# A light first expert gets its own program ahead of the loop over items, with the second half of the token gather in its second quarter

## Chip, cores and metric

The kernel runs on one core of one Trainium2 chip. The metric is the device time of one execution in microseconds (us), taken as the median of several runs.

## What is computed

One inference step of a two-layer decoder for a prompt of 256 tokens and eight sample sequences of four tokens, 288 tokens in all, in float32 with a width of 1024. Layer 0 mixes attention and a recurrent state and has a dense feed-forward part. Layer 1 has a pooling mixer and then a mixture of experts, which is all that matters here:

```python
def moe_ffn(h, router_w, router_b, wg, wu, wd):
    logits = jnp.einsum('btd,de->bte', h, router_w).astype(f32) + router_b
    top_v, top_i = lax.top_k(logits, TOP_K)          # 2 of 8
    gates = jax.nn.softmax(top_v, axis=-1)
    combine = jnp.einsum('btk,btke->bte', gates, jax.nn.one_hot(top_i, N_EXPERTS, dtype=f32))
    y = jnp.zeros(h.shape, f32)
    for e in range(N_EXPERTS):
        y = y + combine[..., e:e + 1] * swiglu(h, wg[e], wu[e], wd[e]).astype(f32)
    return y.astype(h.dtype)
```

Each expert has a gate and an up matrix of 1024 x 3584 and a down matrix of 3584 x 1024, some 44 MB together. 288 tokens with two experts each make 576 rows to compute.

## The kernel before

Every engine runs a program of its own; they meet at semaphores. After the router, the kernel counts the tokens of each expert and gives each of the 576 (token, expert) rows a column, sorted by expert.

**The gather.** `moe_gather` brings the tokens into that order by matmuls: for each of eight channel groups `c` of 128, three blocks of tokens (128, 128 and 32) times a one-hot matrix `hot` of 288 columns, accumulated in PSUM bank `c`. It has two parts: part 0 makes columns 0 to 287 of `xall`, part 1 columns 288 to 575. ScalarE copies the banks of even `c` into `xall` and VectorE those of odd `c` (`gathered`), counted by the semaphores `all_act` and `all_dve`; each of the two reaches 4 after part 0 and 8 after part 1. Part 1 waits for its banks to be copied out.

**The plan.** `moe_plan` on VectorE sorts the experts into items, one word for each in `plan`. Expert 0 always comes first. An item is a heavy expert (over 64 tokens; `held`, and `many` for 176 columns in place of 144), a light expert (up to 64 tokens; `light`), or a pair of both. Each engine reads the word with `slot_of_plan` (a load from SBUF to a register and some register arithmetic) in a loop `Fori(0, ITEMS)`; items without work are skipped. An expert is done in four rounds (quarters of its hidden width), and in a pair every round does the heavy expert's quarter (`heavy_round`) and then the light one's (`light_round`). `by_kind` holds the heavy code twice, for 176 and for 144 columns, so the light code stands behind two heavy bodies.

**A light round** on TensorE: the first part of the hidden width (`hidden(0)`: gate and up for 512 columns, into banks 0 and 1), most of the second part, `turn(0)` (a transpose through the identity, which waits for VectorE's product), the rest of the second part, `down(0)`, `turn(1)`, `down(1)` into bank 2. Then VectorE copies or adds the sum into `sum_few`, which raises `moe_act` to 5 per round. ScalarE does the silu and copies out the turned values. The tokens of an item are put into `xe_few` and `xe` by ScalarE (`take_tokens`), which raises `xe_ready` by 2.

**The weights.** Each quarter has six tiles (gate, up and down, each in a part of 512 and one of 384 hidden columns: 2 MB or 1.5 MB). There is one buffer for each of the six. SyncE issues the loads in program order in `moe_round`, and a load waits until TensorE is done with the same tile of the round before. Expert 0's first quarter is loaded ahead, as soon as the buffers are free of the dense layer's weights.

**The order around the change before it.** VectorE: numbering, one-hot matrix of part 0, the plan (L1064 writes it), one-hot matrix of part 1 (L1094, L985, L986), copies of part 0 (L1098), row numbers (`moe_rows`, L1069 to L1087), copies of part 1, zeros for banks 4 to 7 (L1104), items. ScalarE: copies of part 0 (L969), tokens of item 0 (L753, L758), copies of part 1, items. TensorE: both parts of the gather, then the loop over items, which takes item 0 like the others. All matmuls are recorded under the helper of L1131; a float32 matmul makes two records.

Of the kernel before, what the change touches and what calls it, by code (L numbers as in the profile page):

```python
# [14 lines left out]
P = 128  # L15
# [269 lines left out]
def build_program(nc, a, y_p, y_s, k_p, k_s, v_p, v_s, lf_p, lf_s, st_p, st_s, sh_p, sh_s, pool_p, pool_s):  # L285

    ctx = ExitStack()
    with ctx:
# [332 lines left out]
        def moe_gather(pe, mm):  # L621

            B = banks.tiles
            for part in range(2):
                for blk, (_, w) in enumerate(BLK):
                    pe.wait_ge(s("hot_ready"), 3 * part + blk + 1)
                    for c in range(DC):
                        if part and blk == 0:
                            pe.wait_ge(s("all_dve" if c % 2 else "all_act"), c // 2 + 1)
                        last = mm(B[c][:, 0:N], htok[0:w, blk, P * c:P * (c + 1)], hot[0:w, part, blk, :], blk == 0, blk == 2)  # L630
                        if blk == 2:
                            last.then_inc(s("gather_mm"), 1)
                        elif part == 0 and blk == 0 and c < 4:
                            last.then_inc(s(("moe_down", "moe_turn", "moe_gate", "moe_up")[c]), 2)

        def light_round(pe, mm, R):

# [135 lines left out]
        def scalar_heavy(act, R, k):  # L773

            B = banks.tiles
            for p in range(4):
# [2 lines left out]
                act.wait_ge(*after("moe_act", 5 * R + (-2, 0, 1, 2)[p]))  # L779
                act.activation(sg[:, p % 2, 0:w], B[2 * (p % 2)][:, 0:w], ACT.Silu).then_inc(s("moe_silu"), 3 if p == 3 else 1)  # L780

        def scalar_items(act):

            B = banks.tiles
            with act.Fori(0, ITEMS) as i:
                held, many, light, both, x, heavy = slot_of_plan(act, i)

                def sums_out(k):
                    for j in range(2):
                        act.wait_ge(s("moe_acc"), 3 * R + 1 + j)  # L790
                        act.activation(outT[:, 2 * j:2 * j + 2, 0:k], B[ACC + j][:, 0:2 * k].rearrange("p (c q) -> p c q", c=2),
                                       ACT.Copy).then_inc(s("out_act"), 1)

                def rows_copied(k):
                    act.wait_ge(*after("rows_out", 32 * x))
                    act.wait_ge(s("moe_rows"), 4 * heavy + 1)
                    act.activation(yrow[:, 0, 0:512], B[0][:, :], ACT.Copy)
                    act.wait_ge(s("moe_rows"), 4 * heavy + 3)
                    act.activation(yrow[0:k - P, 1, 0:512], B[2][0:k - P, :], ACT.Copy).then_inc(s("out_act"), 1)

                def rows_stored(k):
                    act.dma_start(slab[bass.ds(row, P), :], yrow[:, 0, :]).then_inc(s("rows_out"), 16)
                    act.dma_start(slab[bass.ds(row + P, k - P), :], yrow[0:k - P, 1, :]).then_inc(s("rows_out"), 16)

                with act.If(held + light > 0):
                    with act.Fori(0, ROUNDS) as r:
                        first = act.snap(ROUNDS * x + r, min_val=0, max_val=ROUNDS * ITEMS)
                        R = act.snap(first + r * both, min_val=0, max_val=ROUNDS * ITEMS)
                        with act.If(held > 0):
                            by_kind(act, many, lambda k: scalar_heavy(act, R, k))  # L810
                            with act.If(r == ROUNDS - 1):
                                by_kind(act, many, sums_out)
                        with act.If(light > 0):
                            scalar_light(act, R + both)
                    done = ROUNDS * x + ROUNDS + ROUNDS * both
                    act.wait_ge(*after("moe_up", 4 * done))
                    take_tokens(act, i + 1)
                    with act.If(held > 0):
                        by_kind(act, many, rows_copied)
                    with act.If(light > 0):  # L820
                        act.wait_ge(*after("rows_out", 32 * x))
                        act.wait_ge(*after("moe_act", 5 * done))
                        act.wait_ge(s("xe_ready"), 2 * i + 4)
                        row = act.value_load(plan[0:1, bass.ds(x + ROW * NPLAN, 1)], min_val=0, max_val=2 * N)
                        for p in range(2):
                            act.dma_start(slab[bass.ds(row, HALF), 512 * p:512 * (p + 1)], sum_few[HALF * p:HALF * (p + 1), :])\
                                .then_inc(s("rows_out"), 16)
                    with act.If(held > 0):
                        act.wait_ge(*after("out_act", 3 * heavy + 3))
                        act.wait_ge(*after("out_dve", 3 * heavy + 3))  # L830
                        act.wait_ge(*after("rows_out", 32 * x + 32 * both))
                        row = act.value_load(plan[0:1, bass.ds(x + both + ROW * NPLAN, 1)], min_val=0, max_val=2 * N)
                        by_kind(act, many, rows_stored)
# [31 lines left out]
        def vector_items(dve):  # L865

            B = banks.tiles
            with dve.Fori(0, ITEMS) as i:
                held, many, light, both, x, heavy = slot_of_plan(dve, i)

# [16 lines left out]
                with dve.If(held + light > 0):  # L887
                    with dve.Fori(0, ROUNDS) as r:
                        first = dve.snap(ROUNDS * x + r, min_val=0, max_val=ROUNDS * ITEMS)
                        R = dve.snap(first + r * both, min_val=0, max_val=ROUNDS * ITEMS)  # L890
                        with dve.If(held > 0):
                            by_kind(dve, many, lambda k: vector_heavy(dve, R, k))
                            with dve.If(r == ROUNDS - 1):
                                by_kind(dve, many, sums_out)
                                dve.wait_ge(*after("out_act", 3 * heavy + 2))
                                for j in range(4):
                                    if j == 2:
                                        dve.wait_ge(*after("out_dve", 3 * heavy + 2))
                                    m = dve.memset(B[ACC + j][:, 0:2 * CAP], 0.0)
                                m.then_inc(s("acc_zero"), 1)  # L900
                        with dve.If(light > 0):
                            vector_light(dve, R + both, r, x)
                    with dve.If(held > 0):
                        by_kind(dve, many, rows_copied)
# [28 lines left out]
        def moe_tensor(pe, mm):  # L933
            pe.wait_ge(s("htok_ready"), 12)
            moe_gather(pe, mm)
            for sem in ("all_act", "all_dve"):
                pe.wait_ge(s(sem), DC)
            pe.wait_ge(*once("planned"))

            with pe.Fori(0, ITEMS) as i:  # L940
                held, many, light, both, x, heavy = slot_of_plan(pe, i)

                with pe.If(held + light > 0):
                    with pe.Fori(0, ROUNDS) as r:
                        first = pe.snap(ROUNDS * x + r, min_val=0, max_val=ROUNDS * ITEMS)
                        pe.wait_ge(s("xe_ready"), 2 * i + 2)
# [10 lines left out]
        def gathered(engine, part, odd):  # L957

            for c in range(odd, DC, 2):
                engine.wait_ge(s("gather_mm"), DC * part + c + 1)  # L960
                yield xall[:, c, N * part:N * (part + 1)], banks.tiles[c][:, 0:N]

        def moe_scalar(act):
            act.activation(small[:, 44:45], ident[:, 0:1], ACT.Silu).then_inc(s("moe_silu"), 2)
            act.activation(small[:, 45:46], ident[:, 0:1], ACT.Copy).then_inc(s("out_act"), 3)
            act.activation(small[:, 46:47], ident[:, 0:1], ACT.Copy).then_inc(s("rows_out"), 32)
            for part in range(2):
                for dst, src in gathered(act, part, 0):
                    act.activation(dst, src, ACT.Copy).then_inc(s("all_act"), 1)  # L969
                if part == 0:  # L970
                    act.wait_ge(s("all_act"), DC // 2)
                    act.wait_ge(s("all_dve"), DC // 2)
                    act.wait_ge(*once("planned"))
                    take_tokens(act, 0)
            act.wait_ge(s("all_act"), DC)
            act.wait_ge(s("all_dve"), DC)
            act.wait_ge(*once("pad_zero"))
            scalar_items(act)

# [109 lines left out]
        def moe_vector(dve, do):  # L1089
# [1 line left out]
            dve.memset(small[:, 32:33], 0.0).then_inc(s("moe_act"), 3)  # L1091
            dve.memset(small[:, 33:34], 0.0).then_inc(s("out_dve"), 3)
            moe_plan(dve, do)
            do(dve.tensor_scalar(slot_hi, slot_at, -float(N), None, ALU.add))  # L1094
            moe_hot(dve, do, 1)
            for part in range(2):
                for dst, src in gathered(dve, part, 1):
                    dve.tensor_copy(dst, src).then_inc(s("all_dve"), 1)  # L1098
                if part == 0:
                    moe_rows(dve, do)  # L1100
            dve.wait_ge(s("all_act"), DC)
            dve.wait_ge(s("all_dve"), DC)
            for i in range(4):
                m = dve.memset(banks.tiles[ACC + i][:, :], 0.0)  # L1104
            m.then_inc(s("acc_zero"), 1)
            vector_items(dve)

        def moe_sync(sp):
# [1806 lines left out]
```

## Time and profile before

| | |
|---|---|
| median of 3 runs | 1809.3 us (1808.19 to 1815.92) |
| profiled execution, its own time | 1808.92 us |
| span of its trace | 1807.0 us |
| TensorE matmul busy | 1656.9 us, 92% of the span |
| VectorE, ScalarE, GpSimd busy | 358.2, 229.8, 90.2 us |
| mean granted TensorE clock | 0.954 |
| moved by DMA | 480.19 MB |

The span runs from the first to the last instruction of the trace. A granted clock of 1.0 is 2.4 GHz, one of 0.5 is 1.2 GHz. In the trace, expert 0 runs from 774 to 875 us, three pairs of a heavy and a light expert from 878 to 1674, the last light expert from 1675 to 1780.

### The profile page before, as it was taken

How to read it: one execution, taken by the hardware profiler on the slowest of the kernel's cores; microseconds unless marked ns; L12 is line 12 of the kernel's file. 1: busy time of each engine (PE TensorE's matmuls, PEld its weight loads, DVE VectorE, ACT ScalarE, POOL GpSimd, SP SyncE). 2: the span in 40 equal slices, each digit the busy share in tenths (PEclk: the TensorE clock that was granted, in tenths of full speed). 3: DMA queues.
4: the chain of work that ended last, by engine and by line, in shares of the span. 5: the costliest groups of instructions: out<-in, count | busy, mean ns of one | idle time of the engine just before them, and what ended most of it. 6: DMA issues, size and time to landing. Idle time of an engine off the chain costs nothing.

```text
span 1807.0 us, 27952 instructions
## 1 busy us (share of the span) xinstructions
PE 1656.9 (92%) x11084; PEld 1213.7 (67%) x11085; DVE 358.2 (20%) x752; ACT 229.8 (13%) x458; POOL 90.2 (5%) x142
## 2 busy tenths in 40 slices
PE   5999799889999998987999999999999999999873
PEld 3677676667777765732778788697779678876321
DVE  2235754520111137510000000100000100001002
ACT  2114333210000013200100000100000100000001
POOL 5000420100000004000000000000000000000001
PEclk8999999799999999888999999999999999999887
DMA  9672234742654377069969879899999999999995
GB/s 339 243 258 94 74 99 107 240 158 93 233 186 140 143 253 257 1 246 387 393 233 342 317 285 337 307 340 363 348 349 377 361 317 355 382 351 346 393 388 193
DMA packets 234962, 480.19 MB, mean 266 GB/s; under 512 B 16319, under 2 KB 90435, under 8 KB 234755
## 3 DMA queue, kind: packets, MB, share of 16 engines
q1 hardware_dynamic: 229259, 470.47, 72.3%
q0 software_dynamic: 4080, 5.44, 1.0%
q10 hardware_dynamic: 1552, 3.28, 0.5%
q8 instruction: 52, 0.85, 0.2%
q14 instruction: 19, 0.16, 0.0%
HBM read 472.13 MB, written 7.38 MB: 265 GB/s over the span
## 4 chain that ended last, share of the span: by engine, by line
PE 80%; DMA 7%; DVE 5%; SPq 3%; issue 2%; ACT 1%; ACTq 0%; DVEq 0%
PE bank L1131 78%; DMA ring<-in_moe_w_up 6%; DMA ring<-in_ada_w 1%; SPq L2824 1%; SPq L2831 1%; SPq L2806 0%; DVE wide L2223 0%; DVE wide L2648 0%; PE bank L737 0%; DMA ring<-in_state_rwkv 0%; DVE wide L2239 0%; DVE ring L2506 0%; PE bank L1325 0%; PE bank L1809 0%; PE bank L659 0%
## 5 line engine op out<-in xcount | busy, mean ns | idle before, releaser
L1131 PE MATMUL bank<-wide,ring 128*128 128x144 f32 (+4 forms) x4560 | 690.7, 318 | 16.5 <-DVE wide L2235 9.3
L1131 PEld LDWEIGHTS bank<-wide,ring 128*128 128x128 f32 (+2 forms) x4560 | 611.8, 184 | 100.4 <-issue 33.9
L1131 PE MATMUL bank<-ring 128*64 128x512 f32 (+4 forms) x1824 | 295.4, 479 | 43.4 <-DMA ring<-in_moe_w_up 30.1
L1131 PE MATMUL bank<-other,ring 128*128 128x144 f32 (+3 forms) x1760 | 269.4, 321 | 0.0
L1131 PEld LDWEIGHTS bank<-other,ring 128*128 128x128 f32 (+1 forms) x1760 | 245.6, 187 | 23.3 <-issue 4.2
L1131 PEld LDWEIGHTS bank<-ring 128*64 128x64 f32 (+2 forms) x1824 | 118.8, 148 | 200.8 <-issue 194.5
L1131 PE MATMUL bank<-ring,other 128*64 128x512 f32 x560 | 128.0, 596 | 8.4 <-ACT other L770 8.4
L843 DVE TENSOR_TENSOR other<-other,bank 64x512 f32<-64x512 f32 (+1 forms) x40 | 24.5, 613 | 435.5 <-ACT other L767 435.5
L1131 PEld LDWEIGHTS bank<-ring,other 128*64 128x64 f32 x560 | 38.4, 137 | 75.4 <-issue 64.3
L861 DVE TENSOR_TENSOR other<-other,bank 128x288 f32<-128x288 f32 (+3 forms) x48 | 20.9, 436 | 342.2 <-PE bank L1131 317.7
L767 ACT ACTIVATE other<-bank 64x512 f32<-64x512 f32 (+1 forms) x40 | 21.6, 540 | 396.2 <-PE bank L1131 396.2
L780 ACT ACTIVATE other<-bank 128x288 f32<-128x288 f32 (+3 forms) x48 | 19.0, 396 | 353.0 <-PE bank L1131 328.8
L1131 PEld LDWEIGHTS bank<-const,other 64*64 64x64 f32 (+3 forms) x424 | 32.6, 155 | 35.9 <-issue 30.9
L1841 ACT ACTIVATE other<-bank 128x512 f32<-128x512 f32 (+6 forms) x71 | 35.3, 527 | 153.1 <-PE bank L1131 129.8
L2785 POOL TENSOR_TENSOR small<-const 128x1 f32<-128x1 f32 x1 | 0.2, 194 | 1051.7 <-DMA expert_rows<-ring 1051.7
L1131 PE MATMUL bank<-ring,silucT 128*32 128x512 f32 x384 | 47.1, 616 | 5.3 <-DMA ring<-in_ada_w 5.3
L2601 DVE TENSOR_TENSOR other<-other,bank 128x288 f32<-128x288 f32 x22 | 10.0, 454 | 163.5 <-PE bank L1131 163.5
L1131 PE MATMUL bank<-const,other 64*64 64x64 f32 (+4 forms) x424 | 40.1, 259 | 0.3
L2122 ACT ACTIVATE other<-bank 128x288 f32<-128x288 f32 x22 | 9.0, 410 | 214.6 <-PE bank L1131 214.6
L1131 PE MATMUL bank<-other 128*128 128x288 f32 (+3 forms) x128 | 31.9, 426 | 2.2 <-DVE wide L1098 1.1
L1131 PE MATMUL bank<-wide,const 128*128 128x288 f32 (+1 forms) x82 | 27.9, 485 | 6.3 <-DVE wide L2239 2.4
L770 ACT ACTIVATE other<-bank 128x256 f32<-128x256 f32 (+1 forms) x40 | 14.3, 356 | 142.5 <-PE bank L659 142.5
(366 smaller groups left out, 871.1 us busy)
## 6 DMA issues: line engine op xcount, KB each, us to landing
ring<-in_moe_w_gate SPq DMA_DIRECT2D x32, 2048.0 KB, 8.8
ring<-in_moe_w_up SPq DMA_DIRECT2D x32, 2048.0 KB, 12.8
ring<-in_moe_w_down SPq DMA_DIRECT2D x32, 2048.0 KB, 16.7
ring<-in_ada_w SPq DMA_DIRECT2D x24, 2048.0 KB, 10.5
ring<-in_moe_w_gate SPq DMA_DIRECT2D x32, 1536.0 KB, 11.6
ring<-in_moe_w_up SPq DMA_DIRECT2D x32, 1536.0 KB, 15.4
ring<-in_moe_w_down SPq DMA_DIRECT2D x32, 1536.0 KB, 16.5
ring<-in_w_in SPq DMA_DIRECT2D x5, 2048.0 KB, 9.0
```

What stands on the lines that cost most here:

```text
L767: act.activation(sg[0:HALF, part, 0:P * n], B[part][HALF:P, 0:P * n], ACT.Silu).then_inc(s("moe_silu"), 2)
L770: act.activation(eaT_few[:, j0:j0 + n, :], B[TURN + part][:, 0:n * HALF].rearrange("p (j q) -> p j q", j=n), ACT.Copy).then_inc(s("moe_sil ...
L780: act.activation(sg[:, p % 2, 0:w], B[2 * (p % 2)][:, 0:w], ACT.Silu).then_inc(s("moe_silu"), 3 if p == 3 else 1)
L843: dve.tensor_tensor(ea[0:HALF, part, 0:P * n], sg[0:HALF, part, 0:P * n], B[part][0:HALF, 0:P * n], ALU.mult)\
L861: dve.tensor_tensor(eaT[:, 2 * p:2 * p + n, 0:k], sg[:, p % 2, 0:n * k].rearrange("p (c q) -> p c q", c=n), B[2 * (p % 2) + 1][:, 0:n * k] ...
L1131: return pe.matmul(out, lhsT, rhs, start=start, stop=stop, skip_group_check=True)
L1841: me.give(act.activation(out, in_, ACT.Copy), sem)
L2122: me.give(act.activation(ffsilu[:, n % 2, :], banks[f"gate{n}"][:, 0:N], ACT.Silu), s("silu_ready"))
L2601: do(TT(ffact[:, i % 2, n % 4, :], ffsilu[:, n % 2, :], banks[f"up{n}"][:, 0:N], ALU.mult), s("act_ready"))
L2785: me.step(pool.tensor_tensor(small[:, 50:51], ident[:, 0:1], ident[:, 0:1], ALU.add), s("pool_chain"))
L2824: return sp.value_load(pages[0:1, NPG * q + j:NPG * q + j + 1], min_val=0, max_val=a["cache_fox_k"].shape[1] - 1)
L2831: sp.dma_start(dst, src).then_inc(s(sem), 16)
```

## The change

If item 0 is light, TensorE runs its four rounds in a program of its own ahead of the loop over items, and the loop skips item 0 (`held + light * i`). `moe_gather` keeps part 0 only. Part 1 is the new `gather_rest`: it goes channel group by channel group, in banks 0 to 3 only, and stands at the start of the second round of that program, behind the wait for the first round's sum (`moe_act` 5). If item 0 is heavy, `gather_rest` runs ahead of the loop instead. ScalarE and VectorE copy the second half at the same places: ahead of the loop if item 0 is heavy, else in round 1 of item 0, for which they test a register in every round. VectorE's one-hot matrix of part 1 and its row numbers move behind the copies of part 0 and the zeros of banks 4 to 7. SyncE's and GpSimd's programs are not changed.

```diff
--- before.py
+++ after.py
@@ -621,17 +621,29 @@
         def moe_gather(pe, mm):
 
             B = banks.tiles
-            for part in range(2):
+            for blk, (_, w) in enumerate(BLK):
+                pe.wait_ge(s("hot_ready"), blk + 1)
+                for c in range(DC):
+                    last = mm(B[c][:, 0:N], htok[0:w, blk, P * c:P * (c + 1)], hot[0:w, 0, blk, :], blk == 0, blk == 2)
+                    if blk == 2:
+                        last.then_inc(s("gather_mm"), 1)
+                    elif blk == 0 and c < 4:
+                        last.then_inc(s(("moe_down", "moe_turn", "moe_gate", "moe_up")[c]), 2)
+
+        def gather_rest(pe, mm, under_first):
+
+            B = banks.tiles
+            if under_first:
+                pe.wait_ge(*after("moe_act", 5))
+            pe.wait_ge(s("hot_ready"), 6)
+            for c in range(DC):
+                if c >= 4:
+                    pe.wait_ge(s("all_dve" if c % 2 else "all_act"), 4 + (c - 4) // 2 + 1)
                 for blk, (_, w) in enumerate(BLK):
-                    pe.wait_ge(s("hot_ready"), 3 * part + blk + 1)
-                    for c in range(DC):
-                        if part and blk == 0:
-                            pe.wait_ge(s("all_dve" if c % 2 else "all_act"), c // 2 + 1)
-                        last = mm(B[c][:, 0:N], htok[0:w, blk, P * c:P * (c + 1)], hot[0:w, part, blk, :], blk == 0, blk == 2)
-                        if blk == 2:
-                            last.then_inc(s("gather_mm"), 1)
-                        elif part == 0 and blk == 0 and c < 4:
-                            last.then_inc(s(("moe_down", "moe_turn", "moe_gate", "moe_up")[c]), 2)
+                    last = mm(B[c % 4][:, 0:N], htok[0:w, blk, P * c:P * (c + 1)], hot[0:w, 1, blk, :], blk == 0, blk == 2)
+                last.then_inc(s("gather_mm"), 1)
+            for sem in ("all_act", "all_dve"):
+                pe.wait_ge(s(sem), DC)
 
         def light_round(pe, mm, R):
 
@@ -779,9 +791,24 @@
                 act.wait_ge(*after("moe_act", 5 * R + (-2, 0, 1, 2)[p]))
                 act.activation(sg[:, p % 2, 0:w], B[2 * (p % 2)][:, 0:w], ACT.Silu).then_inc(s("moe_silu"), 3 if p == 3 else 1)
 
+        def act_rest_copied(act):
+
+            for dst, src in gathered(act, 1, 0):
+                act.activation(dst, src, ACT.Copy).then_inc(s("all_act"), 1)
+            act.wait_ge(s("all_act"), DC)
+            act.wait_ge(s("all_dve"), DC)
+
+        def dve_rest_copied(dve):
+
+            for dst, src in gathered(dve, 1, 1):
+                dve.tensor_copy(dst, src).then_inc(s("all_dve"), 1)
+
         def scalar_items(act):
 
             B = banks.tiles
+            held, _, _, _, _, _ = slot_of_plan(act, 0)
+            with act.If(held > 0):
+                act_rest_copied(act)
             with act.Fori(0, ITEMS) as i:
                 held, many, light, both, x, heavy = slot_of_plan(act, i)
 
@@ -806,6 +833,9 @@
                     with act.Fori(0, ROUNDS) as r:
                         first = act.snap(ROUNDS * x + r, min_val=0, max_val=ROUNDS * ITEMS)
                         R = act.snap(first + r * both, min_val=0, max_val=ROUNDS * ITEMS)
+                        quarter = act.snap(ROUNDS * i + r + ROUNDS * ITEMS * held, min_val=0, max_val=2 * ROUNDS * ITEMS)
+                        with act.If(quarter == 1):
+                            act_rest_copied(act)
                         with act.If(held > 0):
                             by_kind(act, many, lambda k: scalar_heavy(act, R, k))
                             with act.If(r == ROUNDS - 1):
@@ -865,6 +895,9 @@
         def vector_items(dve):
 
             B = banks.tiles
+            held, _, _, _, _, _ = slot_of_plan(dve, 0)
+            with dve.If(held > 0):
+                dve_rest_copied(dve)
             with dve.Fori(0, ITEMS) as i:
                 held, many, light, both, x, heavy = slot_of_plan(dve, i)
 
@@ -888,6 +921,9 @@
                     with dve.Fori(0, ROUNDS) as r:
                         first = dve.snap(ROUNDS * x + r, min_val=0, max_val=ROUNDS * ITEMS)
                         R = dve.snap(first + r * both, min_val=0, max_val=ROUNDS * ITEMS)
+                        quarter = dve.snap(ROUNDS * i + r + ROUNDS * ITEMS * held, min_val=0, max_val=2 * ROUNDS * ITEMS)
+                        with dve.If(quarter == 1):
+                            dve_rest_copied(dve)
                         with dve.If(held > 0):
                             by_kind(dve, many, lambda k: vector_heavy(dve, R, k))
                             with dve.If(r == ROUNDS - 1):
@@ -934,13 +970,23 @@
             pe.wait_ge(s("htok_ready"), 12)
             moe_gather(pe, mm)
             for sem in ("all_act", "all_dve"):
-                pe.wait_ge(s(sem), DC)
+                pe.wait_ge(s(sem), DC // 2)
             pe.wait_ge(*once("planned"))
+
+            held, _, _, _, _, _ = slot_of_plan(pe, 0)
+            with pe.If(held < 1):
+                pe.wait_ge(s("xe_ready"), 2)
+                with pe.Fori(0, ROUNDS) as r:
+                    with pe.If(r == 1):
+                        gather_rest(pe, mm, True)
+                    light_round(pe, mm, r)
+            with pe.Else():
+                gather_rest(pe, mm, False)
 
             with pe.Fori(0, ITEMS) as i:
                 held, many, light, both, x, heavy = slot_of_plan(pe, i)
 
-                with pe.If(held + light > 0):
+                with pe.If(held + light * i > 0):
                     with pe.Fori(0, ROUNDS) as r:
                         first = pe.snap(ROUNDS * x + r, min_val=0, max_val=ROUNDS * ITEMS)
                         pe.wait_ge(s("xe_ready"), 2 * i + 2)
@@ -958,22 +1004,18 @@
 
             for c in range(odd, DC, 2):
                 engine.wait_ge(s("gather_mm"), DC * part + c + 1)
-                yield xall[:, c, N * part:N * (part + 1)], banks.tiles[c][:, 0:N]
+                yield xall[:, c, N * part:N * (part + 1)], banks.tiles[c % 4 if part else c][:, 0:N]
 
         def moe_scalar(act):
             act.activation(small[:, 44:45], ident[:, 0:1], ACT.Silu).then_inc(s("moe_silu"), 2)
             act.activation(small[:, 45:46], ident[:, 0:1], ACT.Copy).then_inc(s("out_act"), 3)
             act.activation(small[:, 46:47], ident[:, 0:1], ACT.Copy).then_inc(s("rows_out"), 32)
-            for part in range(2):
-                for dst, src in gathered(act, part, 0):
-                    act.activation(dst, src, ACT.Copy).then_inc(s("all_act"), 1)
-                if part == 0:
-                    act.wait_ge(s("all_act"), DC // 2)
-                    act.wait_ge(s("all_dve"), DC // 2)
-                    act.wait_ge(*once("planned"))
-                    take_tokens(act, 0)
-            act.wait_ge(s("all_act"), DC)
-            act.wait_ge(s("all_dve"), DC)
+            for dst, src in gathered(act, 0, 0):
+                act.activation(dst, src, ACT.Copy).then_inc(s("all_act"), 1)
+            act.wait_ge(s("all_act"), DC // 2)
+            act.wait_ge(s("all_dve"), DC // 2)
+            act.wait_ge(*once("planned"))
+            take_tokens(act, 0)
             act.wait_ge(*once("pad_zero"))
             scalar_items(act)
 
@@ -1091,18 +1133,16 @@
             dve.memset(small[:, 32:33], 0.0).then_inc(s("moe_act"), 3)
             dve.memset(small[:, 33:34], 0.0).then_inc(s("out_dve"), 3)
             moe_plan(dve, do)
-            do(dve.tensor_scalar(slot_hi, slot_at, -float(N), None, ALU.add))
-            moe_hot(dve, do, 1)
-            for part in range(2):
-                for dst, src in gathered(dve, part, 1):
-                    dve.tensor_copy(dst, src).then_inc(s("all_dve"), 1)
-                if part == 0:
-                    moe_rows(dve, do)
-            dve.wait_ge(s("all_act"), DC)
-            dve.wait_ge(s("all_dve"), DC)
+            for dst, src in gathered(dve, 0, 1):
+                dve.tensor_copy(dst, src).then_inc(s("all_dve"), 1)
+            dve.wait_ge(s("all_act"), DC // 2)
+            dve.wait_ge(s("all_dve"), DC // 2)
             for i in range(4):
                 m = dve.memset(banks.tiles[ACC + i][:, :], 0.0)
             m.then_inc(s("acc_zero"), 1)
+            do(dve.tensor_scalar(slot_hi, slot_at, -float(N), None, ALU.add))
+            moe_hot(dve, do, 1)
+            moe_rows(dve, do)
             vector_items(dve)
 
         def moe_sync(sp):
```

## Rows read from the trace of the kernel before

**Rows 1.** Stretches: length, busy PE, PEld, DVE, ACT, POOL, clock, DMA share, GB/s

```profile
800.00:850.00 50.00, 38.23 (x188) 14.54 (x184) 3.83 (x6) 3.59 (x8) 0.00 (x0) 0.93 1.04 392
...
1500.00:1600.00 100.00, 99.58 (x721) 79.96 (x720) 5.47 (x11) 4.61 (x11) 0.00 (x0) 1.00 0.96 352
```

**Rows 2.** Chain that ended last, 766 to 1676: start us, us, what

```profile
766.66 7.69 issue
774.35 8.85 PE bank L1131 x32
...
796.63 7.11 PE bank L1131 x32
804.17 20.56 DMA ring<-in_moe_w_up
...
853.11 12.91 PE bank L1131 x58
...
876.05 1.60 issue
...
930.98 3.43 issue
...
953.39 64.36 PE bank L1131 x406
...
1170.95 1.41 issue
...
1674.14 1.42 issue
```

**Rows 3.** Timeline, VectorE and ScalarE between plan and first expert

```profile
749.03 0.18 DVE L1064 CAST ring<-low 1x48 int32<-1x48 f32 x1
...
749.94 0.41 ACT L969 ACTIVATE wide<-bank 128x288 f32<-128x288 f32 x1 [0.56 <-PE bank L1131]
...
752.30 1.55 DVE L1098 COPY wide<-bank 128x288 f32<-128x288 f32 x4
...
756.14 0.19 ACT L758 ACTIVATE small<-const 128x1 f32<-128x1 f32 x1
...
757.15 0.16 DVE L1087 TENSOR_TENSOR low<-low 128x3 f32<-128x3 f32 x1
...
767.41 2.11 DVE L1104 MEMSET bank<- 128x512 f32 x4 [0.25 <-DVE wide L1098]
```

**Rows 4.** Timeline, expert 0's first round and the end of its fourth

```profile
774.35 12.68 PE L1131 MATMUL bank<-ring 128*64 128x512 f32 x56 [7.69 <-issue]
...
783.21 0.37 SPq L924 DMA_DIRECT2D ring<-in_moe_w_gate  x1
...
786.96 0.43 PE L1131 MATMUL bank<-const,other 64*128 64x64 f32 x2
...
796.32 0.69 DVE L848 COPY ring<-bank 128x512 f32<-128x512 f32 x1 [5.85 <-PE bank L1131]
...
871.99 2.79 PE L1131 MATMUL bank<-ring,other 128*64 128x512 f32 x12 [0.42 <-ACT other L770]
...
873.68 0.64 ACT L753 ACTIVATE ring<-wide 128x512 f32 x1 [1.74 <-issue]
```

**Rows 5.** Busy time of TensorE alone in stretches: busy us (xrecords), clock, DMA, GB/s

```profile
729.06:754.75 25.69, 23.51 (x124) 0.90 0.00 1
738.32:750.20 11.88, 11.88 (x48) 1.00 0.00 1
752.81:766.66 13.85, 13.85 (x46) 0.84 0.01 1
```

**Rows 6.** DMA queues in 767 to 775, then 950 to 1150: packets, MB, share

```profile
q8 instruction: 2, 0.03, 1.9%
...
DMA packets 29272, 62.91 MB, mean 315 GB/s; under 512 B 560, under 2 KB 12848, under 8 KB 29272
q1 hardware_dynamic: 29272, 62.91, 86.4%
```

## The prediction

> **What bounds the kernel now.** I read the stage windows first. While the first expert runs, the sixteen DMA engines are full and TensorE is not; in the pair items TensorE is above 99% busy in a typical stretch and the DMA engines still follow [rows 1]. So whatever moves the start of the pair items moves the end by as much, and the question is only when TensorE can start item 1.
>
> The chain of waits tells what sets that time now [rows 2]. The second half of the gather ends at 766.66, then come 7.69 us marked "issue", then the first round of expert 0 starts at 774.35. Its first 32 matmul records last 8.85 us; only when they are done are the buffers of gate and up free, and the loads of the second round go out (783.21 in [rows 4]). From there the chain hops from load to load: TensorE resumes on the second round's up weights at 796.63, waits 20.56 us from 804.17 for the third's, and resumes on the fourth's at 853.11. Two steps make 56.48 us, 28.24 each: the first expert is bound by the DMA from the moment that its first matmul phase ends. TensorE starts item 1 at 877.65, 1.60 us after ScalarE's copy of its tokens.
>
> **The change, part by part.** Call T the start of expert 0's first matmul, 774.35 now.
>
> *Earlier start.* The timeline says that expert 0 needs only the first half of the gather [rows 3]: the plan is written at 749.21, ScalarE's last copy of the first half ends at 750.35, and VectorE makes its four copies from 752.30 to 753.85, because it first builds the second half's one-hot matrix (749.21 to 752.30, 3.09 us). The diff puts the copies ahead of it. The last of the four waits for one more matmul group after ScalarE's last one (ScalarE's copies of two groups apart follow at 0.56 + 0.41 = 0.97 us, so 0.48 us later): from 750.42, and with 0.46 us done at 750.9. Today the small ScalarE instruction that releases TensorE, behind the token copy, ends at 756.33, 2.48 us after those copies. So the release comes at 750.9 + 2.48 = 753.4. From such a release to a first matmul in code already run it takes 1.42 us (the light item at 1674.14 [rows 2]); I take 1.3, since the new program has fewer registers to compute. T becomes 754.7: **19.65 us earlier**.
>
> The bound on the other side is the entry now: the second half's copies end at 767.16 (0.25 before the zeros [rows 3]) and the first matmul comes 7.2 us later. In that stretch two packets of 16 KB came on the queue q8, marked "instruction" [rows 6]. I read q8 as TensorE's program: it moves where TensorE reaches code for the first time and not once in 200 us of pair rounds, where every one of the 29272 packets was a weight's. So some 4.7 of those 7.2 us (7.2 less about 2.5 for reading the plan and the 1.42) are spent on fetching code after a long branch over the two heavy bodies. In the new program the branch in the first quarter skips only the 48 matmul records of the gather, and straight code got one packet in 729.06 to 754.75, with 124 records between [rows 5]; so I expect no fetch. If there is one, T is 750.9 + 7.2 = 758.1 and the gain 16.2.
>
> *The gather inside the second quarter.* Its 24 matmuls leave the front and stand before the second round. They take 11.88 us at a granted clock of 1.0, or 13.85 us where half the clock was granted at first [rows 5]; after a busy round I take 11.7. The first round's result is copied 22.66 us after T (796.32 + 0.69 in [rows 4]). Then: gather from T+22.8 to T+34.5, its last copy and the wait for it 0.9, entry 0.3, the second round's first phase 7.1 [rows 2]: T+42.8. Today that phase ends at T+29.4, and as the DMA engines need until about T+37.1 for the second round's weights (28.24 us from 783.2), it is done in time. In the new order they stand idle. The up weights then land 13.42 us after the release (783.21 to 796.63), at T+56.27 in place of T+50.52: **5.75 us lost**, up to 7.9 with the slow gather. No later wait gives it back, since the rounds stay bound by the DMA up to item 1. The banks cost nothing: four copies at 0.97 us a pair follow behind the matmuls. ScalarE and VectorE test a register in every round; they do it while TensorE is in its first phase, 7 us or more, and if that cover were gone it would be some tenths of a us a round.
>
> *VectorE's new order.* Copies until 750.9, four memsets (2.11), the one-hot matrix (3.09), the row numbers (753.85 to 757.31, so 3.46): free at 759.6. It must have multiplied before TensorE's first turn at T+12.6 = 767.3 [rows 4]. Even at an entry of 7.2 us it arrives about when needed. I take 0; bound, 2 us lost.
>
> *Entering the loop later.* TensorE now enters the loop over items after expert 0, not before it. It reads the plan for item 0, branches over the whole body, comes back, reads the plan for item 1 and starts. That long branch goes to code never run. So the fetch that is paid at 767 is not removed but moved behind round 3. The last matmuls there end at T+100.43 (871.99 + 2.79), and the idle time up to 877.65 is 2.87 us, most of it ScalarE's copy (1.74 us of preparation [rows 4], then the copies). Price: the first entry, 7.2, and one more pass through head and end of the loop, 1.5, make 8.7 in place of 2.87: **5.8 us lost**. Bounds: nothing, if the sequencer runs ahead of the matmuls far enough; and with two more fetches of 3.2 us (the first branch from heavy to light shows 3.43 us; from 953.39 a later round runs through the same branch in one piece of 406 records, with some 0.2 us at its joints [rows 2]), 12.2. I take 5.8, as the first entry is the nearest row. The two instructions added elsewhere (a check of the slot ahead of the loop on three engines) lie beside waits and cost nothing.
>
> On this the Trainium skill (Runtime: NRT & Kernel Launch, "Instruction fetch mechanics") says that code is fetched ahead only in sequence, and that a taken branch out of a two-page window waits for a DMA of the target's page. The trace agrees with the first half at 767 and at 931; it does not agree with a window of two pages for TensorE, as no instruction packet is seen in 950 to 1150 although each round there branches over a heavy body. By that rule the branch back to the loop's head and the next page would each be fetched too, and the sum below would be about 1.7 us of gain instead of 8.1.
>
> **The sum.** 19.65 - 5.75 - 5.8 = 8.1 us. The profiled execution took 1808.9 us, 0.4 under the median of the runs shown; against that median of 1809.3 the forecast is 1801.2, rounded to 1801. A measurement of this kernel tells 0.5%, 9.0 us, from no change; the forecast lies just inside.
>
> **Rivals.**
> - *The re-entry hides.* If ScalarE's 2.87 us and the sequencer's lead cover the loop's entry, the loss there is 0 to 1.5: gain 12.4 to 13.9, about 1796. For it: the entry into the other heavy body at 1172, never run before, showed no more than the usual 1.41 us. Against it: 3.43 us at 930.98 [rows 2].
> - *The new program starts no faster.* A fetch at its entry, T = 758.1: gain 4.6, 1804.7.
> - *Several fetches at the re-entry.* Loss 12.2, gain 1.7, 1807.6. For it: two packets at the first entry; against it: the quiet q8 from 950 on.
> - *Slower: the loop's code no longer stays.* If the added program pushes pages of the loop out, each of the 12 pair rounds may pay 3.2 us on its long branch. From the third such stall the gain is gone, from the sixth (8.1 + 9.0 over 3.2) it is slower by over 0.5%; with 12 it is 38 us less 8, near 1839. Against it: the body of the loop has not grown, and the new program is not visited again.
> - *Nothing happens*, if the first expert were held as heavy: the new program would be skipped. The first expert's matmuls are 64 tokens wide in the trace (the 128x512 outputs from 128x64 weights of [rows 4]), so this has next to no chance.
>
> **Numbers.** Forecast 0.49 (gain 5 to 11; about a quarter of it above 9.0), re-entry hidden 0.24, no faster start 0.13, several fetches 0.08, slower 0.04, nothing 0.02. Faster by over 0.5%: 0.24 + 0.13 = 0.37; slower by over 0.5%: 0.05 with mishaps; within 0.5%: 0.58. Range: from the hidden re-entry, 1795, to several fetches, 1808. The likeliest case alone has 1798 to 1804.
>
> **What would show it.** The first 64-row matmul some 20 us earlier, near 755; 48 matmul records with 288 columns between the first and the second round, 12 us long; a gap of some 6 us in the DMA engines' share after the second round's loads; "issue" of 7 to 10 us on TensorE before item 1, with a q8 packet in it. Wrong, if expert 0's rounds are no longer 28.2 us apart, if pair rounds show new gaps, or if item 1 starts under 865 or over 873.

## The result, and the profile after

The changed kernel is slower: 1814.75 us in the median of 20 runs against 1809.69 us in 20 runs of the kernel before, a ratio of 1.0024 with a 95% interval of 1.0016 to 1.0033 (the two medians alone give 1.0028). The forecast was 1801 us in a range of 1795 to 1808: the time went the other way, and past the range. The profiled execution has a span of 1811.9 us against 1807.0, 4.9 us more.

The chain of waits of the changed kernel (start us, us, what) answers to [rows 2]:

```profile
716.86 7.92 PE bank L1171 x48
...
752.94 12.84 PE bank L1171 x58
...
775.46 14.85 PE bank L1171 x48
790.79 0.67 issue
791.46 7.11 PE bank L1171 x32
...
812.16 7.11 PE bank L1171 x32
819.70 21.71 DMA ring<-in_moe_w_up
841.55 12.91 PE bank L1171 x58
...
864.50 7.61 issue
872.11 52.04 PE bank L1171 x336
...
1165.47 8.88 issue
1174.34 55.08 PE bank L1171 x394
...
1427.49 54.34 PE bank L1171 x394
```

The router's matmuls start at 716.86, against 718.31 in the trace before; stretches ahead of it do not depend on the change, and this start varies by itself, from 713.25 to 720.96 us in the traces of the runs below. Measured from there, the two traces differ mainly in four places:

| stretch | before | after | difference |
|---|---|---|---|
| start of the router's matmuls | 718.31 | 716.86 | -1.45 |
| from there to expert 0's first matmul, T | 56.04 | 36.08 | -19.96 |
| from T to the fourth round | 78.76 | 88.61 | +9.85 |
| from the fourth round to item 1 | 24.54 | 30.56 | +6.02 |
| idle at the entry into the second pair | 1.41 | 8.88 | +7.47 |
| the rest (second and third pair 0.74 and 1.67, last light item 0.57) | | | +2.97 |

Their sum is +4.9 us. The early start came as forecast, the gather's new place and the loop's entry ate 15.87 of its 19.96 us, and then a stall appeared 293 us after item 1's start, where the change alters no instruction. In that stretch TensorE does nothing at all (TensorE's columns are the first two after the length):

```profile
1165.47:1174.34 8.87, 0.00 (x0) 0.00 (x1) 0.00 (x0) 0.00 (x0) 0.00 (x0) 0.70 1.05 385
```

No engine is busy, and the DMA engines are full. The next item's work is the first heavy expert of up to 144 tokens (128x144 matmuls), so TensorE enters the second heavy body, which was never run before. The queue view of 1166 to 1175 shows what came in:

```profile
q8 instruction: 3, 0.05, 3.3%
```

These are three packets of TensorE's program, two between 1166.5 and 1167.5 and one just ahead of the first matmul. In the kernel before, the same entry took 1.41 us [rows 2], and no instruction packet came in 1171 to 1175.

### The profile page after: what moved, and what is told of

It reads as the page before. It is cut to its first block, busy times and chain, and to the rows that moved or that the text cites. A ratio compares the mean times of both kernels' runs of the same rounds, so it can differ in the third digit from the quotient of the medians.

```text
span 1811.9 us, 27973 instructions
## 1 busy us (share of the span) xinstructions
PE 1654.2 (91%) x11084; PEld 1211.2 (67%) x11085; DVE 358.2 (20%) x752; ACT 230.4 (13%) x458; POOL 90.4 (5%) x142
## 4 chain that ended last, share of the span: by engine, by line
PE 80%; DMA 6%; DVE 5%; SPq 4%; issue 3%; ACT 1%; ACTq 1%; DVEq 0%
PE bank L1171 78%; DMA ring<-in_moe_w_up 5%; SPq L2864 1%; SPq L2871 1%; SPq L2846 1%; SPq L2856 1%; DMA ring<-in_w_in 1%; DVE wide L2263 0%; DVE wide L2688 0%; PE bank L749 0%; PE bank L1365 0%; DMA ring<-in_state_rwkv 0%; DVE wide L2279 0%; DVE ring L2546 0%; PE bank L671 0%
```

## Experiments

Each of the seven changed programs was also timed beside the kernel before on its chip; ratios are to that kernel. The first three and the fifth have ten runs, the others four or five.

**The gather in the third round.**

```diff
-                pe.wait_ge(*after("moe_act", 5))
+                pe.wait_ge(*after("moe_act", 10))
...
-                        with act.If(quarter == 1):
+                        with act.If(quarter == 2):
...
-                    with pe.If(r == 1):
+                    with pe.If(r == 2):
```

(and the same on VectorE)

> The changed kernel with the second half of the gather in the third round of expert 0 instead of the second. Theory (the gather's cost is the hole that it leaves in the DMA engines): TensorE waits some 6 us for weights ahead of the third round anyway, so the release of the buffers comes at about the time when the engines run out; the fourth round starts 79 to 81 us after the first instead of 88.6, and the time falls by 8 to 9 us against the changed kernel. Rival (the gather's 14.8 us cost TensorE's time wherever they stand): fourth round 88 us after the first, no change.

Measured: 1806.13 us, ratio 0.9994 (0.9984 to 1.0004), 0.30% under the changed kernel's 1.0024. Chain and timeline of this run:

```profile
756.25 12.84 PE bank L1171 x58
...
800.62 14.85 PE bank L1171 x48
...
860.17 7.83 issue
...
1160.80 8.85 issue
```

```profile
837.21 7.09 PE L1171 MATMUL bank<-ring 128*64 128x512 f32 x32 [0.50 <-DMA ring<-in_moe_w_up]
```

The gather takes the same 14.85 us, but the fourth round starts at 837.21, 80.96 us after T, in place of 88.61: 7.65 us back. What the gather cost is a hole in the DMA engines, whose share and GB/s are the last two columns here, first of the changed kernel, then of this run:

```profile
791.50:799.50 8.00, 8.00 (x40) 3.42 (x42) 0.00 (x0) 0.59 (x1) 0.00 (x0) 1.00 0.01 3
```

```profile
822.50:825.50 3.00, 3.00 (x20) 1.44 (x18) 0.61 (x1) 0.59 (x1) 0.00 (x0) 1.00 0.33 80
```

Eight us without transfers have become some two, so the hole makes 6 of the 7.65 us. Both stalls outside expert 0 stay (7.83 and 8.85 us). The rival, 88 us and no change, is out; but the time fell by 5.4 us (the 0.30%), not by the expected 8 to 9.

**No branch over item 0.**

```diff
-            with pe.Fori(0, ITEMS) as i:
+            with pe.Fori(0, ITEMS) as n:
+                i = pe.snap(n + lone, min_val=0, max_val=ITEMS)
...
-                with pe.If(held + light * i > 0):
+                with pe.If(held + light > 0):
```

(`lone` is item 0's `light`)

> The changed kernel with TensorE's loop starting at item 1 where item 0 was light, so that no iteration branches over the whole body. Theory (the 7.6 us before item 1 are the fetch of code behind that long branch): the idle time there falls to 3 us or less, the time by 5 to 6 us. Rival (it is the first entry into the heavy code, or ScalarE's token copy, which stays): 6 us or more stay. The 8.9 us before the second pair stay in both, as the loop's code moves by two instructions only.

Measured: 1808.31 us, ratio 0.9997 (0.9988 to 1.0007). Its chain:

```profile
868.44 1.57 issue
870.01 53.38 PE bank L1172 x336
...
1163.61 9.25 issue
```

The idle time before item 1 falls from 7.61 to 1.57 us, 6.0 us, and item 1 starts as soon after ScalarE's copy as in the kernel before (1.60 us, [rows 2]). No packet of TensorE's program came from 817 to 881 us. So those 6 us were the skipped iteration with its branch to code never run, and neither the heavy code's first entry nor the token copy. The stall at the second pair stays, as both sides expected. By the ratios the time fell by 0.27%, 4.9 us, a little less than the 5 to 6 us of the theory.

**The changed kernel with the loop moved to its old place in a block of 256 instructions.** In straight code one packet of program came for 124 matmul records (729.06 to 754.75, [rows 5]) and 123 weight loads; from that I estimate that a packet is a block of 256 instructions. TensorE's loop stands 323 instructions further on in the changed kernel, which is 67 in a block; 189 more make it 512, two whole blocks.

```diff
             with pe.Else():
                 gather_rest(pe, mm, False)
+                for _ in range(378):
+                    pe.wait_ge(s("hot_ready"), 6)
```

> The changed kernel with 189 instructions in TensorE's branch that never runs, so that the loop over items stands at the same place in a block of 256 instructions as in the kernel before. Theory (the 8.9 us before the second pair come from where the loop's code lies against the fetch blocks): they fall to 1.4 us as before, the time by 7 us; the 7.6 us before item 1 stay. Rival (they come from the first program having taken room, wherever the loop lies): 8.9 us stay.

Measured: 1806.12 us, ratio 0.9989 (0.9975 to 1.0002). Its chain:

```profile
812.77 7.11 PE bank L1173 x32
...
841.00 13.76 PE bank L1173 x58
...
864.80 13.79 issue
878.59 52.78 PE bank L1173 x336
...
1171.40 1.45 issue
1172.85 54.34 PE bank L1173 x394
```

The entry into the second pair is back at 1.45 us, from 8.88, by instructions that never run. But the entry into item 1 grew from 7.61 to 13.79 us, which neither theory had: the branch now also jumps over the padding, and four packets of program came in place of two, the last of them at item 1's first matmul. So in the profile the gain is 2.3 us (span 1809.6), while by the ratios it is 0.35%, 6.3 us, near the 7 us of the theory. The profiled execution, 1811.49 us, is one of the three slowest of the ten (1802.44 to 1812.12): its rows show where the stalls went, not what the padding is worth.

**The kernel before with its loop moved to the changed kernel's place.**

```diff
             pe.wait_ge(*once("planned"))
+            _, _, _, _, ahead, _ = slot_of_plan(pe, 0)
+            with pe.If(ahead > 14):
+                for _ in range(121):
+                    pe.wait_ge(s("hot_ready"), 6)
```

> The kernel before with 67 instructions of TensorE more ahead of the loop, most of them branched over, so that its loop stands in a block as in the changed kernel. Nothing else is changed. Theory (place in the fetch blocks): the entry into the second pair takes 8 to 9 us instead of 1.4, and the time is 7 us longer, plus about 1 us for the added check at the loop's entry. Rival (the changed kernel's first program is the cause): 1.4 us there, at most 1 us longer.

Measured: 1820.25 us, ratio 1.0071 (1.0054 to 1.0087), the slowest of all. Its chain:

```profile
764.67 9.01 issue
773.68 9.95 PE bank L1135 x32
...
825.15 9.82 PE bank L1135 x32
...
853.39 13.55 PE bank L1135 x58
...
1171.13 8.91 issue
1180.05 55.38 PE bank L1135 x394
```

This kernel has neither a first program nor a moved gather, and yet it has the changed kernel's stall, 8.91 us, at the same entry. The check ahead of the loop adds 1.3 us to the first entry (9.01 for 7.69 [rows 2]). Stall and check make 8.8 us, as the theory had it; the time grew by 0.71%, 12.8 us, and the other 4 us lie in small pieces all over the trace that no run explains. With the run before it, the cause of the 7.5 us is shown from both sides: it is the place of the loop's code, and not the first program.

**Another order of the gather.**

```diff
-            for c in range(DC):
...
+            for half in range(2):
                 for blk, (_, w) in enumerate(BLK):
...
+                    for c in range(4 * half, 4 * half + 4):
```

> The changed kernel with the second half of the gather in another order: for the four channel groups in the four banks first all matmuls of one block of tokens, then of the next, instead of all three blocks of one channel group. Theory (changing between weights of 128 and of 32 rows twice for each channel group costs 0.39 us each time): the gather's 48 matmul records take 12.0 to 12.6 us instead of 14.8, the hole in the DMA engines and the time shrink by 2.3 to 2.8 us. Rival (the 14.8 us are the price of accumulating in one bank three times in a row, or of the waits for copies): less than 1 us.

Measured: 1812.48 us, ratio 1.0017 (1.0006 to 1.0027). Its chain:

```profile
776.80 12.50 PE bank L1173 x48
...
810.90 7.11 PE bank L1173 x32
...
840.37 14.21 PE bank L1173 x58
```

The gather takes 12.50 us in place of 14.85; the fourth round starts 86.2 us after T (754.19) in place of 88.6. The weight loads by form, first of the changed kernel's gather, then of this run's (busy us, mean ns | idle before, releasers), show where the time was:

```profile
L1171 PEld LDWEIGHTS bank<-other 128*128 128x128 f32 x32 | 5.4, 189 | 5.3 <-issue 2.7 <-DVE ring L878 1.8
L1171 PEld LDWEIGHTS bank<-other 32*128 32x128 f32 x16 | 2.3, 182 | 3.1 <-issue 3.1
```

```profile
L1173 PEld LDWEIGHTS bank<-other 128*128 128x128 f32 x32 | 5.9, 190 | 3.7 <-DVE ring L880 1.8 <-issue 0.4
L1173 PEld LDWEIGHTS bank<-other 32*128 32x128 f32 x16 | 2.8, 184 | 1.5 <-issue 0.8
```

The "issue" time ahead of the loads falls from 2.7 + 3.1 to 0.4 + 0.8 us when the height of the weights changes three times in place of fifteen. The clock was 1.0 in both. The edit also changes which banks follow each other, so these sums do not yet tell the heights from the rival's three accumulations in a row in one bank. The changed kernel's weight loads in order of time do:

```profile
775.46 0.78 PEld L1171 LDWEIGHTS bank<-other 128*128 128x128 f32 x4 [1.80 <-DVE ring L878]
776.62 0.29 PEld L1171 LDWEIGHTS bank<-other 32*128 32x128 f32 x2 [0.39 <-issue]
777.30 0.78 PEld L1171 LDWEIGHTS bank<-other 128*128 128x128 f32 x4 [0.39 <-issue]
```

The four loads for two blocks of tokens in one bank run in one piece, 0.39 us stand at each change of height, and none of them is a wait for a copy. In matmul time a change cost some 0.2 us (an estimate: 2.35 us for twelve changes). In the whole kernel the gain is not shown: the expected 2.3 to 2.8 us were found in expert 0, but the ratio's interval overlaps with the changed kernel's.

**All three edits together**, with the gather's code once, inside the first program's loop:

```diff
+            pe.wait_ge(*after("moe_act", 10 * lone))
...
+            _, _, lone, _, _, _ = slot_of_plan(pe, 0)
+            pe.wait_ge(s("xe_ready"), 2)
+            with pe.Fori(0, ROUNDS) as r:
+                with pe.If(r == 2):
+                    gather_rest(pe, mm, lone)
+                with pe.If(lone > 0):
+                    light_round(pe, mm, r)
```

> The changed kernel with the gather in the third round and by blocks in four banks, and with TensorE's loop starting at item 1; the gather's code stands once, inside the first program's loop, for a light and for a heavy item 0 alike. Its loop over items stands 93 instructions ahead of its place in the changed kernel, 26 short of the place in a block of 256 that it had in the kernel before. Theory: against the changed kernel 7.6 us from the third round, 2 more from the order, 6 from the loop's start, and 7.5 if the entry into the second pair is again 1.4 us; 1792 to 1800 us. Rival (the earlier start is lost elsewhere whatever is done): not under 1803.

> As the run of all three edits, with 26 instructions, branched over, ahead of the loop, so that TensorE's loop stands in a block as in the kernel before. Theory (place in the fetch blocks): the entry into the second pair is 1.4 us, the first entry into item 1 at most 3 us, and the time 1790 to 1795 us. Rival (place does not decide once the loop starts at item 1): as the run without the 26.

Measured: 1788.1 us, ratio 0.9883 (0.9868 to 0.9899), 4 us under what was expected, and with the 26 instructions 1790.95 us, ratio 0.9905 (0.9888 to 0.9922), inside what was expected. The intervals overlap, so the two are not told apart. In the first one's trace the router's matmuls start at 713.25, 3.6 us ahead of the changed kernel's, which no edit explains. The chains of the two:

```profile
854.40 1.57 issue
...
1148.21 1.59 issue
1149.81 52.67 PE bank L1171 x394
```

```profile
857.03 1.60 issue
...
1152.35 1.60 issue
1153.94 52.67 PE bank L1175 x394
```

Both stalls are gone in both, so 26 instructions ahead of the old place are as good as the old place, while 67 behind it were not. (Where the loop starts at item 1, its body lies two instructions further on.) That the place matters also when the loop starts at item 1 is shown by the run without the branch, with its 9.25 us; the 26 instructions, with 1.60 against 1.59 us, do not show it. The run with them had no packet of program from 775 to 873 us, so the four packets at item 1's entry in the padded run are not needed to be spared the stall. The gather takes 12.51 us in each. By the ratios the first of them is 1.2% under the kernel before and 1.4% under the changed kernel.

## Why the prediction was wrong

*Earlier start*: right. 19.65 us were forecast and 19.96 measured, with the release of TensorE and the entry without a fetch as worked out.

*Entering the loop later*: right in mechanism and size, 5.8 us forecast and 6.02 measured. The run without the branch shows the cause. The Trainium skill (Runtime: NRT & Kernel Launch, "Instruction fetch mechanics") names this mechanism, a taken branch that has to wait for the fetch of its target's page. The trace agrees with it here: two packets of program came in the 7.61 us. Whether both were waited for, it does not show.

*The gather inside the second quarter*: right in mechanism, too small. 5.75 us were forecast and 9.85 measured. Of the 4.1 us missing, 2.95 stand at the third round's start (59.22 us after T for the forecast 56.27). They come from the gather itself, 14.85 us for the 11.7 that I took from a stretch in the old order [rows 5]; I read the diff's new loop order and costed its banks, but not its weight loads. So the hole in the DMA engines, 5.7 us in the forecast (T+37.1 to T+42.8), lasted 8. The last 1.15 us lie between the third and the fourth round, 29.39 us (812.16 to 841.55) for the 28.24 of before. A packet of program came at 812.4 in that stretch; in the run padded to the old place none came between the rounds, and the same step took 28.23 us. Two other runs with such a packet there took 29.5 us: 815.89 to 845.40 in the run without the branch over item 0, and 810.90 to 840.37 in the run with the other order. That fits a packet that holds up full DMA engines; it was not tried by itself.

*The step that failed* is the one that was not in the sum: the loop's code was taken as untouched. "The body of the loop has not grown" was the argument against the slower rival, and the entry at 1172 was cited as a sign that a heavy body never run costs the usual 1.41 us. It did so at one place of the code and not at another. The body did not grow, but 323 more instructions ahead of it moved it by 67 in its block, and the entry into the second heavy body then takes 8.9 us, with packets of its program at both ends. Of the rivals, "the loop's code no longer stays" came nearest, with code fetches in the loop. But it had the added program push pages out, and the shifted kernel before has the stall without that program; and it is not 3.2 us in each of 12 rounds, but 7.5 us once. Of the prediction's own signs of being wrong, the new gap in the pairs came true; item 1 started at 872.11, inside the 865 to 873 that it allowed.

With the terms as measured, -19.96 + 9.85 + 6.02 + 7.47, the change itself costs 3.4 us; without the stall it would have gained 4.1. The other 1.5 us are the front's -1.45 and the 2.97 of the rest; most of the rest are pieces of 54.34 and 52.67 us for the same first round of a pair, and both lengths occur in the kernel before too.

What stays open: which places in the block are bad and why. Three places of the loop's head were seen (the old one and 26 ahead of it good, 67 behind it bad), and the traces do not show which pages TensorE holds. That the stall is a wait for code is read from the packets beside it, and they do not fill it: none starts between 1167.5 and 1174.1, most of the 8.88 us.

## What to carry to other kernels

When code moves out of a loop, cost its new first entry and every long branch to code not yet run, and look for packets of the instruction queues in each "issue" gap; where the bound is one engine through the whole loop, no later slack gives them back. Code ahead of a loop shifts the loop, and the shift alone can cost more than the edit brings: measure the old kernel with inert padding before blaming, or praising, an edit of some us. Work slipped into a DMA-bound stretch belongs where the engine waits for weights anyway, not where it releases the buffers.

## What was not expected of the hardware

- 67 instructions ahead of a loop, most of them branched over, made the kernel before 0.71% slower (0.54% to 0.87%). 7.5 of the 12.8 us are a stall of 8.91 us in place of 1.41 some 400 us later.
- Alternating between weights of 128 and of 32 rows cost time at a full clock: 48 matmul records took 14.85 us with fifteen changes of height, 12.50 with three, and 11.88 with one [rows 5]; 0.39 us between two weight loads stand at each change.
